# Filler products of TensorE taken out between the blocks of a two-layer model and a second block

**Profile.** The page is one execution under the profiler, slowest core; times in us unless marked ns, Lnnn a source line. Parts: engine busy times, 40 slices in busy tenths (PEclk is TensorE's granted clock), DMA queues, the critical chain, the costliest instruction groups (busy, mean ns, idle before and its releaser), DMA issues.

```text
span 1412.7 us, 20571 instructions
## 1 busy us (share of the span) xinstructions
PE 1376.9 (97%) x8062; PEld 1167.5 (83%) x8062; DVE 1140.3 (81%) x1300; ACT 785.8 (56%) x856; POOL 6.5 (0%) x9
## 2 busy tenths in 40 slices
PE   5998999999999999999999999999999999999999
PEld 4987898998997877788788788787887788788887
DVE  3799997878898778989989988988886777676664
ACT  2655443335463747668767768676675443454442
POOL 0000000000000000000000000000000000000000
PEclk9999999999999999999999999999999999999999
DMA  9976699987554557999999999965554334456643
GB/s 355 355 285 223 225 350 330 323 288 250 187 174 135 173 187 257 348 345 313 346 345 312 342 349 343 332 235 179 179 178 150 118 117 164 145 174 219 196 158 112
DMA packets 200467, 345.89 MB, mean 245 GB/s; under 512 B 10592, under 2 KB 89024, under 8 KB 196288
## 3 DMA queue, kind: packets, MB, share of 16 engines
q1 hardware_dynamic: 193392, 338.71, 69.9%
q10 hardware_dynamic: 6992, 6.02, 1.4%
HBM read 343.66 MB, written 1.05 MB: 244 GB/s over the span
## 4 chain that ended last, share of the span: by engine, by line
PE 78%; DVE 12%; issue 4%; ACT 3%; DMA 2%; ACTq 0%; DVEq 0%
PE ps L1504 20%; PE ps L1506 19%; PE ps L1505 19%; PE ps L1572 5%; DVE wlo L2506 5%; PE ps L1574 3%; ACT whi L695 2%; DMA raw<-in_m_w_in 1%; PE ps L2066 1%; PE ps L2309 1%; DVE Z L3000 1%; PE ps L2349 1%; DVE acc L2521 1%; PE ps L1620 1%; DMA X<-in_x 1%
## 5 line engine op out<-in xcount | busy, mean ns | idle before, releaser
L695 ACT ACTIVATE whi<-raw 128x2048 fp32r<-128x2048 f32 (+2 forms) x195 | 357.7, 1835 | 226.8 <-PE ps L1506 186.6
L2506 DVE TENSOR_TENSOR wlo<-raw,whi 128x2048 fp32r<-128x2048 f32 (+2 forms) x195 | 425.1, 2190 | 67.3 <-ACT whi L695 59.7
L1504 PE MATMUL ps<-whi,AHL 128*128 128x512 f32 (+1 forms) x816 | 321.2, 394 | 7.0 <-DVE wlo L2506 4.2
L1505 PE MATMUL ps<-wlo,AHL 128*128 128x512 f32 (+1 forms) x816 | 312.1, 383 | 0.0
L1506 PE MATMUL ps<-whi,AHL 128*128 128x512 f32 (+1 forms) x816 | 312.1, 382 | 0.0
L1504 PEld LDWEIGHTS ps<-whi,AHL 128*128 128x128 f32 x816 | 153.7, 188 | 46.0 <-DVE wlo L2506 12.4
L1506 PEld LDWEIGHTS ps<-whi,AHL 128*128 128x128 f32 x816 | 153.6, 188 | 28.0
L1505 PEld LDWEIGHTS ps<-wlo,AHL 128*128 128x128 f32 x816 | 153.7, 188 | 24.7
L1504 PE MATMUL ps<-whi,HH 128*128 128x512 f32 x432 | 171.5, 397 | 1.1 <-DVE HL L3592 0.6
L1506 PE MATMUL ps<-whi,HL 128*128 128x512 f32 x432 | 168.4, 390 | 0.0
L1505 PE MATMUL ps<-wlo,HH 128*128 128x512 f32 x432 | 168.3, 390 | 0.0
(11 more groups left out here) (428 smaller groups left out, 1902.2 us busy)
## 6 DMA issues: line engine op xcount, KB each, us to landing
raw<-in_w_in SPq DMA_DIRECT2D x26, 1024.0 KB, 5.1
raw<-in_ada_w SPq DMA_DIRECT2D x25, 1024.0 KB, 6.3
raw<-in_moe_w_up SPq DMA_DIRECT2D x24, 1024.0 KB, 7.1
raw<-in_h_w_in SPq DMA_DIRECT2D x16, 1024.0 KB, 5.6
raw<-in_moe_w_gate SPq DMA_DIRECT2D x16, 1024.0 KB, 7.2
raw<-in_moe_w_down SPq DMA_DIRECT2D x16, 1024.0 KB, 6.2
acc<-in_moe_w_down SPq DMA_DIRECT2D x16, 1024.0 KB, 7.2
Z<-in_ada_w SPq DMA_DIRECT2D x14, 1024.0 KB, 7.1
```

The source lines that it names most:

```text
L695: act.activation(whi[:, h, 0:n], w.at[s][:, 0:n], ACT.Copy).then_inc(w_hi, 1)
L1504: pe.matmul(o, sh, mh, start=first, stop=False)
L1505: pe.matmul(o, sh, ml, start=False, stop=False)
L2506: dve.tensor_tensor(wlo[:, h, 0:n], w.at[s][:, 0:n], whi[:, h, 0:n].bitcast(fp), ALU.subtract)\
```

**Old kernel.**

| what | value |
|---|---|
| time, median of 3 runs | 1417.22 us (1416.54 to 1417.97) |
| the profiled execution's own time | 1414.53 us |
| its span in the trace | 1412.7 us |
| TensorE (PE) busy | 1376.9 us, 97% |
| VectorE (DVE) busy | 1140.3 us, 81% |
| ScalarE (ACT) busy | 785.8 us, 56% |
| mean granted clock of TensorE | 0.996 |
| chain that ended last, TensorE's share | 78% |
| chain that ended last, VectorE's share | 12% |

**Computes.**

```python
def first_block(x, c, ...):
    cond = jax.nn.silu(c)
    for layer in range(DEPTH):
        mod = (cond @ ada_w[layer] + ada_b[layer])[:, None, :]
        shift1, scale1, gate1, shift2, scale2, gate2 = jnp.split(mod, 6, axis=-1)
        hn = rmsnorm(x, norm1_w[layer]) * (1 + scale1) + shift1
        y = mlstm_mixer(hn, ...) if layer % 2 == 0 else hgrn2_mixer(hn, ...)
        x = x + gate1 * y
        hn = rmsnorm(x, norm2_w[layer]) * (1 + scale2) + shift2
        y = swiglu(hn, ...) if layer % 2 == 0 else moe_swiglu(hn, ...)
        x = x + gate2 * y
    return rmsnorm(x, final_norm_w)

def moe_swiglu(h, router_w, wg, wu, wd):
    logits = (t @ router_w).astype(jnp.float32)
    top_logits, top_idx = lax.top_k(logits, TOP_K)
    gates = jnp.einsum('tk,tke->te', softmax(top_logits), one_hot(top_idx, N_EXPERTS))
    for e in range(N_EXPERTS):
        y = y + gates[:, e:e + 1] * swiglu(t, wg[e], wu[e], wd[e])

def second_block(x, mem, ...):
    h = rms_norm(x, g_mix)
    proj = h @ w_in
    # three attentions with gated merge, then x = x + merged @ w_out
    h2 = rms_norm(x, g_ffn)
    x = x + (jax.nn.silu(h2 @ w_gate) * (h2 @ w_up)) @ w_down
```

**Patch.** All calls of `keep_busy` between blocks, behind HGRN's end, in the router and ahead of the third block's first products are taken out, 49 filler products in all. Those at the program's beginning stay. Nothing else is touched, and nothing is computed otherwise.

```diff
@@ -1608,10 +1608,9 @@
                 for _ in range(n):
                     pe.matmul(ps[:, bank, 0:SEQ], ident, ones[:, :], start=True, stop=True)
 
-            def transposes(w, before=0):
+            def transposes(w):
 
                 stage[0] += 1
-                keep_busy(w, before)
                 for q in range(2):
                     pe.wait_ge(ts_ready, 2 * stage[0] - 1 + q)
                     bank = pair(w)
@@ -1990,7 +1989,6 @@
 
             pe.wait_ge(hn_half, 1)
             normed_half(0)
-            keep_busy(w, 6, spare_bank)
             new_input()
             sum_bank = pair(w)
             first_bank = pair(w)
@@ -2015,7 +2013,7 @@
             sum_columns(sum_bank + 1, 4).then_inc(ada_sum, 1)
             m_unit(w, second_bank, 4, 4, KT, by_tile=True)
 
-            transposes(w, 11)
+            transposes(w)
             new_input()
             assert w.pair == PAIR_FFN
             def second_gate():
@@ -2034,7 +2032,7 @@
 
             group(w, after_first=first_columns_sum)
 
-            transposes(w, 10)
+            transposes(w)
             new_input()
             assert w.pair == PAIR_LEVELS
             group_of = [a.rearrange("p (g t) -> p g t", g=16) for a in (hk, hq)]
@@ -2189,7 +2187,6 @@
             ins.then_inc(small_mm, 1)
             back_transposes(1, 0).then_inc(t_back, 1)
             back_transposes(1, 1).then_inc(t_back, 1)
-            keep_busy(w, 4)
 
             pe.wait_ge(tokens_set, 1)
             for i in range(TT):
@@ -2257,7 +2253,6 @@
 
             m_unit(w, bank, 4, 4, KT, between=lambda: mixed_transposes(0))
             mixed_transposes(1)
-            keep_busy(w, 3)
             new_input()
 
             def qk_transposes(n):
```

**Outcome.** Change in run time: +0.35%.

| kernel | time, median | runs |
|---|---|---|
| before | 1416.11 us (1414.26 to 1417.97) | 10 |
| after | 1420.90 us (1420.12 to 1422.15) | 10 |

The ratio is 1.0035, with a 95% interval of 1.0027 to 1.0043: slower by about 5.0 us (3.8 to 6.1); the medians themselves differ by 4.8 us. The profiled execution of the kernel after took 1421.29 us with a span of 1419.4 us.

What follows compares the result with a forecast made beforehand. TensorE, 97% busy and with its products most of the chain of waits, was taken as the bound. Clock losses of about 10.5 us, less about 1.5 us hidden by VectorE, gave 1426.0 us, range 1420.5 to 1432.0.

Steps and rivals of the forecast that it cites:

- The fillers are off the path: At the passages between blocks, fillers run while TensorE awaits VectorE; removing 98 records of about 0.23 us shortens nothing directly.
- The holes lower the clock: In idle stretches of 6.1, 4.8 and 4.8 us and shorter ones, TensorE's clock falls to 1.2 GHz from 2.4.
- 2 to 2.5 us for each long passage: Loss at each of the three long passages, since the transposes (2.01 us a passage) run slow too.
- The router's gathers, +2 us: In the router, the gathers behind its small products were to lose 2 us more.
- Heads' end, +1.5 us: At the heads' end, where shorter holes of 2 to 4 us appear, 1.5 us were to be lost.
- The last passage, +0.3 us: At the last passage, which is short, 0.3 us were to be lost.
- VectorE hides 1.5 us: VectorE, full behind the passages, was to hide about 1.5 us of the summed loss.

**Why the prediction was right in its direction and twice too large in its size.**

The main cause of the measured +4.8 us (1416.11 to 1420.90) is TensorE's clock behind the three long passages, ahead of the FFN, of HGRN and of the router. With the fillers taken out of these three alone the kernel took 1421.1 us beside 1416.05: +5.1 us by the medians, +4.4 us (2.7 to 6.1) by the ratio of the runs, which is not quite the quotient of the medians. The granted clock there fell from 1.00 to 0.77 over 15 us each, that is 6.9 us at 1.2 GHz instead of 2.4, and the 16 transposes of each passage took 3.7 us instead of 2.01. That it is the work which counts, and not the presence or the place of the instructions, was shown by keeping all fillers there but over 8 columns instead of 256: 1420.9 us beside 1415.86, +5.9 us (3.5 to 8.4) by the ratio.

The forecast of 1426.0 us lies 5.1 us above the measured time. Of these 1.1 us are its starting value (1417.22 us from three runs, 1416.11 from ten), and 4.0 us its sum (+8.8 against +4.8). The measured time is 0.4 us inside the lower end of the forecast's range (1420.5 to 1432.0): the range holds it by its width, and not because the terms were right.

- **The fillers are off the path: right.** TensorE lost 11.9 us of busy time and the span did not shrink; in front of each long passage the transposes still waited for VectorE's scaled rows, now 6.0, 4.6 and 4.8 us instead of 1.2, 0.3 and 0.
- **The holes lower the clock: right.** It fell in all three long passages and at the heads' end. The forecast took it from one hole of 2.87 us ahead of the expert loop, behind which products stood 0.43 us apart instead of 0.23, and called it the one comparable hole; the same trace has one of 2.08 us in the third block behind which the clock stayed up.
- **2 to 2.5 us for each long passage: about right.** The two profiles put them at 2.6, 2.1 and 1.9 us, 6.6 in all; in the profile with only these fillers gone they were 2.2, 1.6 and 1.9 us. The timed difference (+4.4 to +5.1 us) is less; within its interval (2.7 to 6.1) this may be noise, and the cause is not shown.
- **The router's gathers, +2 us: this is the step that failed.** With only the router's fillers gone the time was 1414.8 us beside 1416.05, -1.0 us (-2.3 to +0.3). The first gathers did run at 1.2 GHz (3.68 us instead of 2.17), and the second ones, which add the low parts of the tokens, began 1.8 us later. But the expert loop began at 532.13 us beside 532.04: the delay went into the hole ahead of the loop, which shrank from 2.87 us to 1.27. The forecast had the gathers on the path; in the kernel before the chain that ended last goes past them, through VectorE's low parts of the tokens and of the experts' input, between which it finishes those of a weight unit. This is at least 2 of the 4.0 us between the forecast's sum and the measured move. The forecast also did not ask what would become of the loop's first eight products, which were slow in the kernel before (0.43 us apart, 1.6 us lost) and whose hole it used as its measure. They were fast in the profile of the whole change, which gained 1.4 us between the gathers and the loop's products. But they were also fast in a profile with the router's fillers in place (only those of the heads' end and the third block gone), so that gain is not shown to come from this change, and the router's -1.0 us does not exclude zero.
- **Heads' end, +1.5 us: too large.** 1.6 us were lost on products, but VectorE's second half of the normed heads, for which the transposes behind them wait, gave 0.7 us back. With the fillers of the heads' end and of the third block gone the kernel took 1416.8 us beside 1416.05, +0.3 us (-1.0 to +1.4) by the ratio, where the forecast's two terms give +1.8.
- **The last passage, +0.3 us: nothing was lost there.** In the profile of the whole change the difference of the starts goes from 6.95 to 6.67 us.
- **VectorE hides 1.5 us: not seen where it was said.** From the FFN to its end, and from HGRN's beginning to its end, the starts of the same instructions in the two traces stay 4.46 and 6.5 us apart: what a long passage loses is not won back in the block behind it. What is hidden lies at short passages: 0.7 us at the heads' end, and the 1.8 us of the gathers in the hole ahead of the expert loop.

The Trainium skill, page "TensorE: Matmul & The Clock Gate", Part 1, says that the gate's measure of activity runs freely and is not reset by a kernel. The traces fit that, though they do not show the phase of the gate: the same hole of about 2.1 us in the third block was followed by 1.2 GHz in three of the eight profiles (1.7 us lost in each) and by full speed in five. The executions of one kernel spread by 4 us (1414.3 to 1418.2), and the clock goes with the time: of 23 executions of the kernel before, the fastest (1414.46 us) has a mean granted clock of 0.998 and the slowest (1418.24 us) one of 0.995. So a difference between two profiles (here 6.7 us) is not that of the kernels, and a loss can stand in one execution and not in the next.

What stays open: with 5 fillers in each long passage the kernel took 1424.8 us beside 1416.05, +8.6 us, of which 4.4 us are one stall of TensorE behind the expert loop's first product that the trace puts down to nothing but issue. It was in neither the profile with 7 fillers (1416.4 us, +0.7 us) nor in the one with none. The kernels differ only in the number of fillers ahead of the loop, and two transfers of instructions lie inside the stall, so the way in which the program is fetched is a guess that lies near; but such transfers lie at the loop's start in the kernel before too, without a stall, and nothing was run to try it.

**What to carry to other kernels.**

Fillers that stand in a hole which another engine ends cost nothing here as long as they end before the release, and are worth what the clock costs behind the hole: in these profiles 1.5 to 2.8 us where it fell behind a hole of 2 to 6 us. They pay only where TensorE's own work behind the hole is on the path; ask of each place who is awaited next (ahead of the expert loop it was VectorE, and no gain of the router's fillers could be measured). Before pricing a change of the clock, look whether a low stretch already stands nearby, since it may be absent in the next execution, and compare medians, as each profile carries such stretches by chance.

**What was not expected of the hardware.**

- With 5 fillers in each long passage, holes of 3.81 and 2.45 us, with work in front of them, were still followed by slow transposes (3.67 and 2.82 us instead of 2.01), while a second hole of 2.45 us was not; nor were holes of 1.58 and 1.59 us with 7 fillers.
- 22 tiny products over 2.52 us did not keep the clock up: the hole behind them was 3.61 us, the transposes took 3.67 us.
- One kernel, with 17 fillers fewer ahead of a loop, stood still for 4.37 us inside the loop's first unit, with nothing to wait for.
